# A 64-row token tile in a split-precision feed-forward product: high and low parts side by side in one matmul operand, and that tile taken first

## The chip, the cores and the metric

The kernel runs on one core of one Trainium2 chip. The metric is the device time of one execution in microseconds (us), as the median of several runs. The engines are named as in the profile: PE (TensorE; PEld is its weight load), DVE (VectorE), ACT (ScalarE), POOL (GpSimd), SP (SyncE, which here issues the DMAs).

## The reference, cut to what matters

One inference step of a one-layer encoder over two groups of tokens: a prompt of 1024 frames and a sample of 64 frames of a running stream. Both go through the same layers; the last of them is the one that is changed here:

```python
D_MODEL = 1024
SEQ = 1024          # prompt tokens
DEC_SEQ = 64        # sample tokens
D_FF = 4 * D_MODEL

def ffn(x, g_pre, w1, w2, g_post):
    h = rms_norm(x, g_pre)
    return rms_norm(jnp.square(jax.nn.relu(h @ w1)) @ w2, g_post)

xp = xp + ffn(xp, g_ffn_pre[l], w1[l], w2[l], g_ffn_post[l])
...
xs = xs + ffn(xs, g_ffn_pre[l], w1[l], w2[l], g_ffn_post[l])
```

All data are float32. The weights are 1024 x 4096 (w1) and 4096 x 1024 (w2).

## The kernel before

The tokens are handled as nine tiles: `t` = 0 to 7 are the prompt's, 128 tokens each, and `t` = 8 (`NP`) is the sample's, 64 tokens (`rows_of`, L71; `tok`, L76). `T` is 1088, the columns of all tokens.

Matmuls run in a reduced float32 format. To keep float32 precision each operand is split in a high part (a rounded copy) and a low part (what rounding left), and a product is taken in three passes: high x high, low x high, high x low. `gemm_features` (L174) does so with the weights as stationary operand and the tokens as moving one, `gemm_tokens` (L187) with 128 (or 64) tokens as stationary operand and 512 weight columns as moving one.

`feed_forward` (L1755) goes over the 4096 hidden features in 16 steps of 256, each of them two groups `j` = 0, 1 of 128 features. Steps 1 to 14 are a hardware loop of two steps each, step 15 is written out behind it. Step `s` has these parts:

- PE `up(s)` (L1926): the hidden features of all tokens, two groups of 72 matmuls, into PSUM banks 2 to 7. Then PE `down(s - 1)` (L1934): the product with 256 rows of w2, in 18 units `u`. A unit is one token tile and one half of 512 output columns (`t, half = u // 2, u % 2`), 2 x 3 matmuls into PSUM bank `u % 2`. Unit `u` may start when DVE has added unit `u - 2` to `y` in SBUF (the wait on `y_added`, L1942).
- ACT `step` (L1848): for each `j`, ReLU from PSUM (L1855), the high part of the w1 tile of the next step (`split_hi`, L145), then the high part `fh` of the squares (L1862). At the end, when all 18 units of `down(s - 1)` are done, the high parts of the two w2 tiles. In the last step there is no further w1 tile.
- POOL `split` (L1833): the low part of each weight tile behind its high part (`split_lo`, L151).
- DVE `step` (L1900), an order written out by hand: square and low part of `j` = 0; then the 18 adds of `down(s - 1)`, with `square(s, 1)` behind the second add and `low(s, 1)` behind the fourth:

```python
for u in range(U):
    add(s - 1, u, it)
    if u == 1:
        square(s, 1, it)
    if u == 3:
        low(s, 1, it)
```

Behind the steps comes `down(15)` together with the epilogue (class `Epilogue`, L1292) of each tile in turn: DVE adds the tile's two units; ACT takes the sum of squares (L1354); POOL makes 1/rms in two small operations (L1361, L1363); DVE multiplies (L1377); POOL adds the residual (L1390, `residual`) for the first seven tiles in turn, DVE for the last two; SP stores the tile (L1340). POOL's order is `rstd(t)`, then `residual(t - 1)` (L1434). DVE's order in turn is the adds of tile `t`, then the multiplication of tile `t - 1` (L1915). The sample is the last tile, and its store, of 64 rows, the last one.

Of the kernel before, what the change touches and what calls it, by code (L numbers as in the profile page):

```python
# [22 lines left out]
F32 = mybir.dt.float32  # L23
# [7 lines left out]
P = 128  # L31
# [1260 lines left out]
class Epilogue:  # L1292
# [6 lines left out]

    def __init__(self, c, m, tag, y, x_src, x_dst, g_post, g_pre, trans_bank, late=None, x_room=None, bufs=2):  # L1300
        sem = c.sem
        self.c, self.y, self.x_src, self.x_dst, self.g_post, self.g_pre, self.trans_bank = c, y, x_src, x_dst, g_post, g_pre, trans_bank
        self.bufs = bufs
# [12 lines left out]
        if g_pre is not None:  # L1316
            self.xn_done, self.tr_done, self.hi_done, self.lo_done = (sem(tag + n) for n in ("_xn_done", "_tr_done", "_hi_done", "_lo_done"))
# [14 lines left out]
    def load(self, sync, t):  # L1332

        if t >= 2:
            sync.wait_ge(self.added, t - 1)
        sync.dma_start(self.x[0:rows_of(t), t % 2, :], self.x_src(t)).then_inc(self.x_in[t % 2], 16)

    def store(self, sync, t):
        sync.wait_ge(self.added, t + 1)
        sync.dma_start(self.x_dst(t), self.new[0:rows_of(t), t % self.bufs, :]).then_inc(self.stored[t % self.bufs], 16)  # L1340

# [4 lines left out]
    def square(self, act, t, of_x):  # L1346

        r, n = rows_of(t), self.order(t, of_x)
# [5 lines left out]
        act.activation(self.junk[0:r, :].rearrange("p (b n) -> p b n", b=2), self.new[0:r, t % self.bufs, :].rearrange("p (b n) -> p b n", b=2) if of_x else self.y(t),  # L1354
                       ACT.Square, accum_out=self.ss[0:r, n:n + 1]).then_inc(self.sq_done, 1)

    def rstd(self, pool, t, of_x):

        r, n = rows_of(t), self.order(t, of_x)
        pool.wait_ge(self.sq_done, n + 1)  # L1360
# [4 lines left out]
    def add(self, dve, t):  # L1365

        r, n = rows_of(t), self.order(t, False)
# [9 lines left out]
        dve.scalar_tensor_tensor(out=new, in0=self.y(t), scalar=self.rs[0:r, n:n + 1], in1=self.g[0:r, 0, :].rearrange("p (b n) -> p b n", b=2),  # L1377
                                 op0=ALU.mult, op1=ALU.mult).then_inc(self.normed, 1)
# [6 lines left out]
    def residual(self, eng, t):  # L1385

        r = rows_of(t)
        eng.wait_ge(self.normed, t + 1)
# [3 lines left out]
    def norm(self, dve, t):  # L1392

        r, n = rows_of(t), self.order(t, True)
        dve.wait_ge(self.rs_done, n + 1)
# [9 lines left out]
    def transposes(self, pe, t):  # L1405
        r = rows_of(t)
        pe.wait_ge(self.xn_done, t + 1)
# [6 lines left out]
    def hi(self, act, t):  # L1414
        act.wait_ge(self.tr_done, t + 1)
        act.activation(self.c.hth[:, :, tok(t)], self.psum(t)[:, :, 0:rows_of(t)], ACT.Copy).then_inc(self.hi_done, 1)

    def lo(self, dve, t):
        dve.wait_ge(self.hi_done, t + 1)
        dve.tensor_tensor(self.c.htl[:, :, tok(t)], self.psum(t)[:, :, 0:rows_of(t)], self.c.hth[:, :, tok(t)].bitcast(F32),  # L1420
                          ALU.subtract).then_inc(self.lo_done, 1)
# [333 lines left out]
def feed_forward(c, m):  # L1755
# [16 lines left out]
    e = Epilogue(c, m, "fe", lambda t: y[0:rows_of(t), t, :].rearrange("p (b n) -> p b n", b=2),  # L1772
                 lambda t: c.x2[tok(t), :], lambda t: c.o_y[0, tok(t), :] if t < NP else c.o_ys[0], c.g_ffn_post, None, None, late, bufs=3)
    y_zero, relu_done, sq_done, f_hi, f_lo, b_done, y_added = (sem("f_" + n) for n in ("y_zero", "relu_done", "sq_done", "f_hi", "f_lo", "b_done", "y_added"))
# [3 lines left out]
    BASE = 32  # L1778
    a_done = sem("f_a_done")

# [25 lines left out]
    with nc.Block() as block:  # L1806
# [40 lines left out]
        def _(act):  # L1847
# [24 lines left out]
            for t in range(NT):  # L1872

                act.wait_ge(y_added, BASE + U * (STEPS - 1) + 2 * t + 2)
                e.act_step(act, t)

        @block.vector
        def _(dve):
            def square(s, j, it):
                dve.wait_ge(relu_done, it * 8 + (4 * s + 2 * j + 2))  # L1880
                if s or j:

                    dve.wait_ge(f_lo, it * 4 + (2 * s + j))  # L1883
                dve.tensor_tensor(sq[:, :], relu[:, :], relu[:, :], ALU.mult).then_inc(sq_done, 1)  # L1884

            def low(s, j, it):
                dve.wait_ge(f_hi, it * 4 + (2 * s + j + 1))  # L1887
                dve.tensor_tensor(fl[:, s % 2, j, :], sq[:, :], fh[:, s % 2, j, :].bitcast(F32), ALU.subtract).then_inc(f_lo, 1)

            def add(s, u, it):  # L1890

                t, half = u // 2, u % 2
                r = rows_of(t)
                dve.wait_ge(b_done, it * (2 * U) + (BASE + U * s + u + 1))  # L1894
# [20 lines left out]
            for t in range(NT + 1):  # L1915
# [3 lines left out]
                if t >= 1:  # L1919

                    dve.wait_ge(y_added, BASE + U * (STEPS - 1) + 2 * t)
                    e.dve_step(dve, t - 1)

        @block.tensor
        def _(pe):
# [8 lines left out]
            def down(s, it):  # L1934

                for j in range(2):
                    c.w.wait(pe, b_tile(s, j), off=it * 8)
                pe.wait_ge(f_lo, it * 4 + (2 * s + 2))
                for u in range(U):
                    t, half = u // 2, u % 2  # L1940
                    n = slice(512 * half, 512 * half + 512)
                    pe.wait_ge(y_added, it * (2 * U) + (BASE + U * s + u - 1))  # L1942
                    last = gemm_tokens(pe, ps[0:rows_of(t), u % 2, :], [fh[:, s % 2, j, tok(t)] for j in range(2)], [fl[:, s % 2, j, tok(t)] for j in range(2)],
                                       [c.w.hi[:, b_slot(s, j), n] for j in range(2)], [c.w.lo[:, b_slot(s, j), n] for j in range(2)])
                    last.then_inc(b_done, 1)
# [106 lines left out]
```

## Time and profile before

| what | value |
|---|---|
| median of 3 runs | 1773.6 us (1771.23 to 1778.52) |
| the profiled execution | 1772.79 us, its span 1771.1 us |
| PE busy | 1623.8 us, 92% of the span |
| PE weight loads | 1394.2 us, 79% |
| DVE busy | 901.1 us, 51% |
| ACT busy | 605.1 us, 34% |
| POOL busy | 479.2 us, 27% |
| lines with the matmuls of the feed-forward layer on the chain that ended last | L182 21%, L196 20% of the span |
| granted PE clock over the execution | 0.975 of full |

The feed-forward layer begins at 963.8 us and takes the rest of the span. In the profile "idle before" is the time that an engine stood still just before an instruction, with what released it; the chain that ended last is followed back from the last instruction to what released each step. Matmuls are pipelined: the ends shown for them overlap the next starts, so the distance from start to start is what one costs.

### The profile page before, as it was taken

To read this page: it belongs to the slowest core of one execution; us is meant where nothing else is said; L and a number is where in the kernel's file an instruction comes from. 1 tells how busy PE (TensorE), PEld (TensorE's weight loads), DVE (VectorE), ACT (ScalarE), POOL (GpSimd) and SP (SyncE) were. 2 spreads that over 40 slices of the span, in tenths; PEclk is the share of its full clock that TensorE was granted. 3 is DMA by queue.
4 is the path that set the end of the run, shared out by engine and by line. 5 is a ranking of instruction groups with operands and counts; after the bars stand their busy time and mean duration, and the time that the engine had idled before them with its cause. 6 is when DMAs were issued, how large, how long until landed. Compare 5 with 4: busy or idle time off the path is not lost. (4 is left out here: it accounts for less than half of the span.)

```text
span 1771.1 us, 23157 instructions
## 1 busy us (share of the span) xinstructions
PE 1623.8 (92%) x8451; PEld 1394.2 (79%) x8451; DVE 901.1 (51%) x1532; ACT 605.1 (34%) x1062; POOL 479.2 (27%) x335
## 2 busy tenths in 40 slices
PE   5988999999677888999899999999999999999995
PEld 4975997888455556879777989888888889888884
DVE  7238999911665665540855333434433333434438
ACT  5346676222555574322633211111111111111112
POOL 5133110317533523211213321212112221211116
PEclk9999999999889999999999999999999999999999
DMA  5122211310100004413233211111011111111006
GB/s 196 56 66 67 77 48 51 101 45 1 31 28 27 0 27 131 131 60 108 84 110 105 72 47 37 47 36 47 24 47 47 47 47 36 47 36 47 24 24 178
DMA packets 88191, 108.17 MB, mean 61 GB/s; under 512 B 6081, under 2 KB 65217, under 8 KB 88129
## 3 DMA queue, kind: packets, MB, share of 16 engines
q1 hardware_dynamic: 88128, 107.35, 20.0%
q8 instruction: 38, 0.62, 0.1%
q14 instruction: 25, 0.20, 0.0%
HBM read 88.05 MB, written 19.28 MB: 61 GB/s over the span
## 5 line engine op out<-in xcount | busy, mean ns | idle before, releaser
L151 POOL TENSOR_TENSOR w_lo_ring<-w_raw_ring,w_hi_ring 128x1024 fp32r<-128x1024 f32 (+1 forms) x97 | 238.1, 2466 | 825.2 <-ACT w_hi_ring L145 824.7
L1898 DVE TENSOR_TENSOR f_y<-f_y,ps 128x512 f32<-128x512 f32 (+1 forms) x288 | 195.6, 684 | 257.8 <-PE ps L196 257.8
L182 PE MATMUL ps<-hth,w_hi_ring 128*128 128x384 f32 (+2 forms) x1176 | 268.6, 332 | 4.3 <-PEq L1582 1.8
L182 PE MATMUL ps<-htl,w_hi_ring 128*128 128x384 f32 (+2 forms) x1176 | 266.4, 330 | 0.0
L182 PE MATMUL ps<-hth,w_lo_ring 128*128 128x384 f32 (+2 forms) x1176 | 266.2, 330 | 0.0
L196 PE MATMUL ps<-w_hi_ring,f_fh 128*128 128x512 f32 (+1 forms) x576 | 226.8, 394 | 18.8 <-DVE f_y L1898 18.8
L196 PE MATMUL ps<-w_hi_ring,f_fl 128*128 128x512 f32 (+1 forms) x576 | 224.9, 391 | 0.0
L196 PE MATMUL ps<-w_lo_ring,f_fh 128*128 128x512 f32 (+1 forms) x576 | 224.4, 390 | 0.0
L182 PEld LDWEIGHTS ps<-hth,w_hi_ring 128*128 128x128 f32 (+1 forms) x1176 | 203.4, 189 | 8.7 <-issue 5.8
L182 PEld LDWEIGHTS ps<-htl,w_hi_ring 128*128 128x128 f32 (+1 forms) x1176 | 203.1, 189 | 0.6
L182 PEld LDWEIGHTS ps<-hth,w_lo_ring 128*128 128x128 f32 (+1 forms) x1176 | 202.7, 188 | 0.6
L145 ACT ACTIVATE w_hi_ring<-w_raw_ring 128x1024 fp32r<-128x1024 f32 (+1 forms) x91 | 94.4, 1054 | 287.9 <-PE ps L196 265.1
L1884 DVE TENSOR_TENSOR f_sq<-f_relu 128x1088 f32<-128x1088 f32 x32 | 55.7, 1739 | 196.9 <-ACT f_relu L1855 196.9
L196 PEld LDWEIGHTS ps<-w_hi_ring,f_fh 128*128 128x128 f32 (+1 forms) x576 | 104.6, 182 | 51.8 <-DVE f_y L1898 27.4
L1855 ACT ACTIVATE f_relu<-ps 128x768 f32<-128x768 f32 x64 | 36.5, 622 | 281.5 <-PE ps L182 281.5
L196 PEld LDWEIGHTS ps<-w_lo_ring,f_fh 128*128 128x128 f32 (+1 forms) x576 | 104.7, 182 | 26.5
L196 PEld LDWEIGHTS ps<-w_hi_ring,f_fl 128*128 128x128 f32 (+1 forms) x576 | 104.7, 182 | 24.8
L961 DVE TENSOR_SCALAR_CACHE_REDUCE p_junk<-mask,p_cand 128x384 uint8<-128x384 f32 (+5 forms) x162 | 113.4, 760 | 1.1
L1262 PE MATMUL ps<-h_pt,h_v 128*64 128x256 f32 (+1 forms) x320 | 73.9, 381 | 11.6 <-ACT h_pt L1132 11.4
L800 ACT ACTIVATE p_same<-mask,p_cand 128x896 bf16<-128x896 f32 (+1 forms) x62 | 67.4, 1090 | 45.7 <-DVE p_cand L974 45.7
L1211 DVE CUSTOM_DVE_ANT_0 h_s<-ps,mask 128x128 f32<-128x128 f32 (+8 forms) x72 | 52.0, 723 | 60.8 <-PE ps L1280 59.0
L1262 PEld LDWEIGHTS ps<-h_pt,h_v 128*64 128x64 f32 x320 | 43.3, 144 | 43.3 <-issue 14.1
(236 smaller groups left out, 2544.2 us busy)
## 6 DMA issues: line engine op xcount, KB each, us to landing
w_raw_ring<-in_w SPq DMA_DIRECT2D x64, 512.0 KB, 3.9
w_raw_ring<-in_w_in SPq DMA_DIRECT2D x24, 512.0 KB, 4.0
n_xin<-in_x_prompt SPq DMA_DIRECT2D x8, 512.0 KB, 5.8
w_raw_ring<-in_w_o SPq DMA_DIRECT2D x8, 512.0 KB, 4.3
oe_x<-in_x_prompt SPq DMA_DIRECT2D x8, 512.0 KB, 4.4
x<-oe_new SPq DMA_DIRECT2D x8, 512.0 KB, 5.0
me_x<-x SPq DMA_DIRECT2D x8, 512.0 KB, 4.2
x<-me_new SPq DMA_DIRECT2D x8, 512.0 KB, 4.9
```

Source lines behind the costliest of these rows:

```text
L145: act.activation(self.hi[:, slot, 0:width], self.raw[:, g % 2, 0:width], ACT.Copy).then_inc(self.hi_done, 1)
L151: pool.tensor_tensor(self.lo[:, slot, 0:width], self.raw[:, g % 2, 0:width], self.hi[:, slot, 0:width].bitcast(F32), ALU.subtract).then_in ...
L182: last = pe.matmul(c.ps[0:width, bank + b, 0:size], part[:, slot, k * width:(k + 1) * width], x[:, k, o:o + size], start=(k == 0 and n == ...
L196: last = pe.matmul(out, x[k], w[k], start=(k == 0 and n == 0), stop=(k == len(xh) - 1 and n == 2))
L800: act.activation(same[:, x, 0:LIM[SEL[j]]], sc, ACT.Sign, bias=cand[:, j:j + 1].bitcast(F32), accum_out=count[:, j:j + 1]).then_inc(signed, 1)
L961: dve.tensor_scalar(junk[0:sc.shape[0], x % 2, 0:sc.shape[1]], sc, against(j), None, op, ALU.add, accum_out=col(count, j)).then_inc(counte ...
L1211: dve.tensor_tensor_reduce(out=s.rearrange("p (b n) -> p b n", b=n), in0=ps[0:r, 2 * (u % 2):2 * (u % 2) + n, 0:LIM[i] // n], in1=c.mask[0 ...
L1262: last = pe.matmul(ps[0:HD, 6 + i // 4, a % 512:a % 512 + end - a], vs[:, j, h], pt[:, j, a:end], start=(j == 0), stop=(j == i))
L1855: act.activation(dst, src, ACT.Relu).then_inc(relu_done, 1)
L1884: dve.tensor_tensor(sq[:, :], relu[:, :], relu[:, :], ALU.mult).then_inc(sq_done, 1)
L1898: dve.tensor_tensor(out, out, ps[0:r, u % 2, :], ALU.add).then_inc(y_added, 1)
```

## The change

The second product's sample tile is taken in another form, in three parts.

The operand: `fh` and `fl` become views of one tile `fhl`, in which the sample's 64 high columns are followed at once by its 64 low columns (`fls`). A matmul of the sample takes these 128 columns as its stationary operand: rows 0 to 63 of the result are the high part's product, rows 64 to 127 the low part's. Two passes (with the high and with the low part of w2) replace three, so a sample unit has 4 matmuls for 6. The low part is now made by two DVE instructions, of 1024 and of 64 columns.

The order: `TURN` puts the sample tile first in `down` and in the DVE adds (units 0 and 1), and in the epilogue (`turn` of `Epilogue`). The places of `square(s, 1)` and `low(s, 1)` between the adds stay.

The end: the two halves of the sample's sum lie in different partitions. ACT copies the lower one (64 x 1024) to `part`, DVE adds it to the upper one behind the fourth add of `down(15)`, and then the epilogue of the sample goes on. The last tile of the epilogue, and the last store, is now prompt tile 7 with 128 rows.

```diff
-    fh = m.put("f_fh", [P, 2, 2, T], F32R)
-    fl = m.put("f_fl", [P, 2, 2, T], F32R)
+    TURN = [NP] + list(range(NP))
+    fhl = m.put("f_fhl", [P, 2, 2, 2 * T], F32R)
+    fh, fl, fls = fhl[:, :, :, 0:T], fhl[:, :, :, T + DEC:2 * T], fhl[:, :, :, T:T + DEC]
...
+    part = m.put("f_part", [DEC, D])
...
             for t in range(NT):
 
                 act.wait_ge(y_added, BASE + U * (STEPS - 1) + 2 * t + 2)
+                if t == 0:
+                    act.activation(part[:, :], y[DEC:P, NP, :], ACT.Copy).then_inc(low_out, 1)
+                    act.wait_ge(low_added, 1)
                 e.act_step(act, t)
...
             def low(s, j, it):
                 dve.wait_ge(f_hi, it * 4 + (2 * s + j + 1))
-                dve.tensor_tensor(fl[:, s % 2, j, :], sq[:, :], fh[:, s % 2, j, :].bitcast(F32), ALU.subtract).then_inc(f_lo, 1)
+                dve.tensor_tensor(fl[:, s % 2, j, :], sq[:, 0:SEQ], fh[:, s % 2, j, 0:SEQ].bitcast(F32), ALU.subtract).then_inc(f_lo, 1)
+                dve.tensor_tensor(fls[:, s % 2, j, :], sq[:, SEQ:T], fh[:, s % 2, j, SEQ:T].bitcast(F32), ALU.subtract).then_inc(f_lo, 1)
 
             def add(s, u, it):
 
-                t, half = u // 2, u % 2
-                r = rows_of(t)
+                t, half = TURN[u // 2], u % 2
+                r = P
...
                 if t >= 1:
 
+                    if t == 1:
+                        dve.wait_ge(low_out, 1)
+                        dve.tensor_tensor(y[0:DEC, NP, :], y[0:DEC, NP, :], part[:, :], ALU.add).then_inc(low_added, 1)
+                        dve.wait_ge(low_added, 1)
                     dve.wait_ge(y_added, BASE + U * (STEPS - 1) + 2 * t)
                     e.dve_step(dve, t - 1)
...
                 for u in range(U):
-                    t, half = u // 2, u % 2
+                    t, half = TURN[u // 2], u % 2
                     n = slice(512 * half, 512 * half + 512)
                     pe.wait_ge(y_added, it * (2 * U) + (BASE + U * s + u - 1))
...
+                    if t == NP:
+                        for j in range(2):
+                            for i, w in enumerate((wh, wl)):
+                                last = pe.matmul(ps[:, u % 2, :], fhl[:, s % 2, j, SEQ:T + DEC], w[j], start=(j == 0 and i == 0), stop=(j == 1 and i == 1))
+                    else:
+                        last = gemm_tokens(pe, ps[:, u % 2, :], [fh[:, s % 2, j, tok(t)] for j in range(2)], [fl[:, s % 2, j, tok(t)] for j in range(2)], wh, wl)
                     last.then_inc(b_done, 1)
```

## Rows read from the trace of the kernel before

**Rows 1.** Busy time in a stretch: us, PE, PEld, DVE, ACT, POOL, clock, DMA share, GB/s
```profile
1250.00:1350.00 100.00, 98.13 (x509) 87.52 (x508) 38.21 (x44) 16.83 (x20) 19.56 (x8) 1.00 0.15 42
```
**Rows 2.** The chain in order of time, 1150 to 1215: start us, us, what
```profile
1160.84 19.42 PE ps L196 x84
```
**Rows 3.** Timeline of PE, 1253 to 1263: start us, us, what, [idle before <-releaser]
```profile
1253.85 0.39 PE L196 MATMUL ps<-w_hi_ring,f_fh 128*128 128x512 f32 x1
...
1259.09 0.39 PE L196 MATMUL ps<-w_lo_ring,f_fh 128*128 128x512 f32 x1
1260.41 0.50 PE L196 MATMUL ps<-w_hi_ring,f_fh 128*128 128x512 f32 x1 [0.93 <-DVE f_y L1898]
```
**Rows 4.** Timeline of DVE, 1250 to 1352, the same stretch
```profile
1256.79 0.69 DVE L1898 TENSOR_TENSOR f_y<-f_y,ps 128x512 f32<-128x512 f32 x1 [0.67 <-PE ps L196]
1257.40 2.35 DVE L1884 TENSOR_TENSOR f_sq<-f_relu 128x1088 f32<-128x1088 f32 x1
1259.68 1.27 DVE L1898 TENSOR_TENSOR f_y<-f_y,ps 128x512 f32<-128x512 f32 x2
1260.93 1.29 DVE L1888 TENSOR_TENSOR f_fl<-f_sq,f_fh 128x1088 fp32r<-128x1088 f32 x1
```
**Rows 5.** Timeline of ACT, the same stretch
```profile
1255.08 1.06 ACT L145 ACTIVATE w_hi_ring<-w_raw_ring 128x1024 fp32r<-128x1024 f32 x1
```
**Rows 6.** Timeline of POOL, the same stretch
```profile
1256.21 2.40 POOL L151 TENSOR_TENSOR w_lo_ring<-w_raw_ring,w_hi_ring 128x1024 fp32r<-128x1024 f32 x1 [9.43 <-ACT w_hi_ring L145]
```
**Rows 7.** Waits, 900 to 1703: who <- whom: us, times, longest
```profile
PE ps L196 <- DVE f_y L1898: 13.1, 14, 0.9
```
**Rows 8.** Timelines of DVE, ACT and POOL in `down(14)`, the last step
```profile
1708.18 1.28 DVE L1888 TENSOR_TENSOR f_fl<-f_sq,f_fh 128x1088 fp32r<-128x1088 f32 x1
...
1711.84 0.69 DVE L1898 TENSOR_TENSOR f_y<-f_y,ps 128x512 f32<-128x512 f32 x1 [0.69 <-PE ps L196]
...
1707.80 1.99 ACT L145 ACTIVATE w_hi_ring<-w_raw_ring 128x1024 fp32r<-128x1024 f32 x2
...
1708.93 5.17 POOL L151 TENSOR_TENSOR w_lo_ring<-w_raw_ring,w_hi_ring 128x1024 fp32r<-128x1024 f32 x2 [24.90 <-ACT w_hi_ring L145]
```
**Rows 9.** Timelines of POOL and DVE, first step: two POOL instructions and one of DVE
```profile
983.31 5.97 POOL L151 TENSOR_TENSOR w_lo_ring<-w_raw_ring,w_hi_ring 128x1024 fp32r<-128x1024 f32 x2 [9.43 <-ACT w_hi_ring L145]
...
984.79 2.24 DVE L1888 TENSOR_TENSOR f_fl<-f_sq,f_fh 128x1088 fp32r<-128x1088 f32 x1 [1.18 <-ACT f_fh L1862]
```
**Rows 10.** Timelines of ACT, POOL and DVE in the epilogue, from 1726
```profile
1730.28 1.06 ACT L1354 ACTIVATE fe_junk<-f_y 128x1024 bf16<-128x1024 f32 x1 [20.49 <-DVE f_y L1898]
...
1731.79 0.55 POOL L1363 TENSOR_TENSOR fe_rs<-fe_ms,neg_half 128x1 f32<-128x1 f32 x1
...
1735.03 2.41 POOL L1390 TENSOR_TENSOR fe_new<-fe_new,fe_x 128x1024 f32<-128x1024 f32 x1
...
1737.53 1.05 POOL L1361 TENSOR_SCALAR fe_ms<-fe_ss 128x1 f32<-128x1 f32 x1
...
1739.17 2.40 POOL L1390 TENSOR_TENSOR fe_new<-fe_new,fe_x 128x1024 f32<-128x1024 f32 x1
...
1763.36 1.23 DVE L1390 TENSOR_TENSOR fe_new<-fe_new,fe_x 128x1024 f32<-128x1024 f32 x1
```
**Rows 11.** DMA issues, 1763 to 1767.5, then 1767.6 to 1771.2: KB, us to landing
```profile
o_y<-fe_new SPq DMA_DIRECT2D x2, 512.0 KB, 3.7
...
o_ys<-fe_new SPq DMA_DIRECT2D x1, 256.0 KB, 2.9
```
**Rows 12.** Busy time of stretches with an idle PE and behind them, columns as Rows 1
```profile
687.20:689.10 1.90, 0.00 (x0) 0.00 (x0) 1.57 (x1) 1.90 (x3) 1.79 (x1) 1.00 0.90 347
689.10:692.00 2.90, 2.86 (x13) 2.40 (x14) 2.90 (x3) 0.81 (x2) 0.00 (x0) 1.00 1.02 315
962.00:963.80 1.80, 0.00 (x0) 0.01 (x1) 0.69 (x1) 0.60 (x1) 0.17 (x1) 1.00 0.00 0
963.80:967.00 3.20, 3.19 (x12) 3.20 (x13) 0.00 (x0) 0.00 (x0) 3.20 (x1) 0.51 0.69 165
```

More of the change, by code:

```diff
@@ L1292, with __init__ @@
 class Epilogue:
-    def __init__(self, c, m, tag, y, x_src, x_dst, g_post, g_pre, trans_bank, late=None, x_room=None, bufs=2):
+    def __init__(self, c, m, tag, y, x_src, x_dst, g_post, g_pre, trans_bank, late=None, x_room=None, bufs=2, turn=range(NT)):
         sem = c.sem
         self.c, self.y, self.x_src, self.x_dst, self.g_post, self.g_pre, self.trans_bank = c, y, x_src, x_dst, g_post, g_pre, trans_bank
-        self.bufs = bufs
+        self.bufs, self.turn = bufs, turn
         self.x = (x_room or m).put(tag + "_x", [P, 2, D])
@@ L1346, in square @@
     def square(self, act, t, of_x):
-        r, n = rows_of(t), self.order(t, of_x)
+        r, n = rows_of(self.turn[t]), self.order(t, of_x)
         if n >= 1:
@@ L1353, in square @@
             act.wait_ge(self.added, t + 1)
-        act.activation(self.junk[0:r, :].rearrange("p (b n) -> p b n", b=2), self.new[0:r, t % self.bufs, :].rearrange("p (b n) -> p b n", b=2) if of_x else self.y(t),
+        act.activation(self.junk[0:r, :].rearrange("p (b n) -> p b n", b=2), self.new[0:r, t % self.bufs, :].rearrange("p (b n) -> p b n", b=2) if of_x else self.y(self.turn[t]),
                        ACT.Square, accum_out=self.ss[0:r, n:n + 1]).then_inc(self.sq_done, 1)
     def rstd(self, pool, t, of_x):
-        r, n = rows_of(t), self.order(t, of_x)
+        r, n = rows_of(self.turn[t]), self.order(t, of_x)
         pool.wait_ge(self.sq_done, n + 1)
@@ L1365, in add @@
     def add(self, dve, t):
-        r, n = rows_of(t), self.order(t, False)
+        r, n = rows_of(self.turn[t]), self.order(t, False)
         if t == 0:
@@ L1376, in add @@
         new = self.new[0:r, t % self.bufs, :].rearrange("p (b n) -> p b n", b=2)
-        dve.scalar_tensor_tensor(out=new, in0=self.y(t), scalar=self.rs[0:r, n:n + 1], in1=self.g[0:r, 0, :].rearrange("p (b n) -> p b n", b=2),
+        dve.scalar_tensor_tensor(out=new, in0=self.y(self.turn[t]), scalar=self.rs[0:r, n:n + 1], in1=self.g[0:r, 0, :].rearrange("p (b n) -> p b n", b=2),
                                  op0=ALU.mult, op1=ALU.mult).then_inc(self.normed, 1)
@@ L1385, in residual @@
     def residual(self, eng, t):
-        r = rows_of(t)
+        r = rows_of(self.turn[t])
         eng.wait_ge(self.normed, t + 1)
@@ L1392, in norm @@
     def norm(self, dve, t):
-        r, n = rows_of(t), self.order(t, True)
+        r, n = rows_of(self.turn[t]), self.order(t, True)
         dve.wait_ge(self.rs_done, n + 1)
@@ L1405, in transposes @@
     def transposes(self, pe, t):
-        r = rows_of(t)
+        r = rows_of(self.turn[t])
         pe.wait_ge(self.xn_done, t + 1)
@@ L1415, in hi @@
         act.wait_ge(self.tr_done, t + 1)
-        act.activation(self.c.hth[:, :, tok(t)], self.psum(t)[:, :, 0:rows_of(t)], ACT.Copy).then_inc(self.hi_done, 1)
+        act.activation(self.c.hth[:, :, tok(t)], self.psum(t)[:, :, 0:rows_of(self.turn[t])], ACT.Copy).then_inc(self.hi_done, 1)
     def lo(self, dve, t):
         dve.wait_ge(self.hi_done, t + 1)
-        dve.tensor_tensor(self.c.htl[:, :, tok(t)], self.psum(t)[:, :, 0:rows_of(t)], self.c.hth[:, :, tok(t)].bitcast(F32),
+        dve.tensor_tensor(self.c.htl[:, :, tok(t)], self.psum(t)[:, :, 0:rows_of(self.turn[t])], self.c.hth[:, :, tok(t)].bitcast(F32),
                           ALU.subtract).then_inc(self.lo_done, 1)
@@ L1770, in feed_forward @@
     sq = m.put("f_sq", [P, T])
+    part = m.put("f_part", [DEC, D])
     m.at = max(m.at, late.at + 4 * 3 * D)
     e = Epilogue(c, m, "fe", lambda t: y[0:rows_of(t), t, :].rearrange("p (b n) -> p b n", b=2),
-                 lambda t: c.x2[tok(t), :], lambda t: c.o_y[0, tok(t), :] if t < NP else c.o_ys[0], c.g_ffn_post, None, None, late, bufs=3)
+                 lambda t: c.x2[tok(t), :], lambda t: c.o_y[0, tok(t), :] if t < NP else c.o_ys[0], c.g_ffn_post, None, None, late, bufs=3, turn=TURN)
     y_zero, relu_done, sq_done, f_hi, f_lo, b_done, y_added = (sem("f_" + n) for n in ("y_zero", "relu_done", "sq_done", "f_hi", "f_lo", "b_done", "y_added"))
```

14 lines of the change are left out of this document (6 added, 8 removed).

## The prediction

> **What bounds the kernel now.** I read three views of the feed-forward stage, in this order. The busy table says who has no time to spare: in 100 us PE works 98.1 us, DVE 38, ACT 17 and POOL 20, and PE's clock is at its upper level, 2.4 GHz [rows 1]. So a matmul less is time less, unless PE then waits. The table of waits says what PE does in the missing 2%: between 900 and 1703 us it waits 14 times for a DVE add, 0.9 us each, and for nothing else in the steps [rows 7]. That is once in each of `down(0)` to `down(13)`. The chain shows that such a wait is on the path: from the release on, 84 matmuls run without a break for 19.42 us, 0.231 us each [rows 2]; 84 are the 14 units 4 to 17. So a `down` has two parts: its first four units and what ends the wait, and then a block that nothing shortens unless its own matmuls do.
>
> What ends the wait is seen when the four engines' timelines are laid side by side, in a `down` that begins at 1253.85 [rows 3]. ACT has the high part of the next w1 tile at 1256.14 [rows 5]. POOL begins its low part at 1256.21 and is done at 1258.61 [rows 6]. DVE ends its second add at 1257.48 and starts `square(s, 1)` at 1257.40, but that takes 2.35 us, to 1259.75; uncontended instructions of the same size and with two operands in SBUF take 1.29 us [rows 4]. It ends 1.14 us after POOL does: it has waited for POOL. Add 2 is queued behind it and, with add 3, runs from 1259.68 in 1.27 us [rows 4], so add 2 is done at about 1260.37, and PE's unit 4 starts at 1260.41 [rows 3]. Without the wait it would have started at 1259.09 + 0.23 = 1259.32.
>
> **The change part by part.** The sum is made against the profiled execution, 1772.8 us (its span of 1771.1 and 1.7 around it, which stay), 0.8 below the median of 1773.6.
>
> Fewer matmuls. Each sample unit loses two, so each `down` loses 4 x 0.23 = 0.92 us of PE, and 16 of them 14.7 us. This is the whole gain that there is to have. The 128 columns for 64 as stationary operand I cost at nothing: the prompt units have 128 and their matmuls cost the same 0.23.
>
> Sample first, `down(0)` to `down(13)`. The four saved matmuls lie in units 0 and 1, ahead of the wait. Start to start: add 1 comes 0.92 us earlier, at 1255.87, and ends at 1256.56; the square can be issued at about 1256.5. POOL starts at 1256.21 as before, since its chain (end of `up`, ReLU, high part) knows nothing of the sample [rows 5, 6]. POOL is still first, by 0.3 us. The square then still ends 1.14 us behind POOL, at 1259.75, add 2 at 1260.37, and unit 4 starts at 1260.41. Before it PE now stands for 0.93 + 0.92 = 1.85 us. Behind it come the same 14 prompt units as before, 84 matmuls [rows 2]. Gain: 0 in each of these 14, where 12.9 us were saved.
>
> Low part in two. DVE's cost falls by about 1 ns a column (0.69 us for 512, 1.29 for 1088 [rows 4]), which leaves some 0.15 us for the start of an instruction, so the second one adds 0.15 to 0.2 us. It delays add 4 from about 1262.1 to 1262.3, end 1263.0; unit 6 needs it at 1260.41 + 12 x 0.23 = 1263.2. It is hidden, with 0.2 us to spare; without that cover it would cost at most 14 x 0.2 = 2.8 us.
>
> `down(14)`, the last step, has no w1 tile and so no POOL instruction ahead of the square. All of DVE and ACT moves 0.92 us forward with the adds. The low part moves from 1708.18 to 1707.3 and its 1024 columns end at 1708.5. ACT's two w2 tiles move from 1707.80 to 1706.9; POOL, which began at 1708.93, is ready at 1708.0 [rows 8]. So POOL stands ready before the 64-column instruction is issued. Row for such a meeting: in the first step POOL has two instructions in 5.97 us; DVE's low part is issued at 984.79, inside the first, and ends at 987.03, so it had its turn between the two [rows 9]. Who waits goes ahead of the other's second instruction. So POOL goes first, and the 64 columns wait 2.4 us [rows 6], to about 1711.1. Add 4 is queued behind them and ends at about 1711.75; unit 6 starts there. Before, add 6 began at 1711.84 [rows 8], which is unit 6's start plus its 1.38 us plus 0.2 to the add: 1710.26. Cost: +1.5 us. If instead DVE goes first, unit 6 starts 0.9 us early: -0.9. I take +1.5.
> The Trainium skill (SBUF — State Buffer, Who interferes with whom) says that a DVE instruction with two SBUF inputs and a POOL instruction that reads SBUF exclude each other, and that issue order decides who blocks. POOL's is issued half a microsecond ahead of the 64-column one, so the rule gives +1.5 as well; a rule by which DVE's queue kept its turn would give -0.9.
>
> The end, `down(15)` with the epilogue. Before, ACT's sum of squares of the first tile starts at 1730.28, right behind the tile's second add [rows 10]. Now it also waits for two more units (2 x 1.37), for the DVE add of the two halves (64 x 1024, priced by 1.23 [rows 10]), and saves 0.92: 1730.28 + 2.74 + 1.23 - 0.92 = 1733.33. The copy to `part` starts with the second add and takes about 1.06; two prompt units hide it. From there: ACT 1.25, POOL 0.27 + 0.55, to 1735.4; DVE multiplies to 1736.75, and POOL's next small operation is held behind it as in the row of 1.05, then 0.55 more: the first residual starts at 1737.4 and not at 1735.03 [rows 10]. +2.3 us. From the first residual to the second are 4.14 us (1735.03, 1739.17 [rows 10]), against 2.8 us of matmuls for a tile, so the rest of the epilogue is POOL and DVE in turn and passes the delay on in full. Between: PE must stand some 3.3 us for add 4 of this `down`, since DVE waits for the first tile. Its clock may then fall; a tile's 12 matmuls at half clock are 5.1 us against a period of 4.14, so one tile could lose up to 1 us. I take 0.
>
> The last store is 512 KB for 256 KB: 3.7 for 2.9 us to landing [rows 11]. +0.8.
>
> Sum: 0 (fourteen downs) + 1.5 + 2.3 + 0.8 = +4.6, 1777.4 us. Bounds from the open terms: -0.9 for +1.5, +1 for the clock in the end, 0 to +2.8 for the low part: +2.2 to +8.4, 1775.0 to 1781.2.
>
> **The rivals.**
> A, the gain is kept. If the square came before POOL's instruction, it would end at about 1257.8, add 2 at about 1258.9 at the latest and unit 4 would hardly wait; then each of the 14 gains its 0.92 and perhaps part of the old 0.93. Time: 1777.4 - 12.9 = 1764.5, down to 1758 with half of the old waits. For it: only 0.3 us separate the two starts. Against: both are fixed to the end of `up`, and the same 0.3 holds in each step.
> B, slower: PE's clock. The wait before unit 4 doubles to 1.85 us. In the trace PE stands 1.8 us at 962 to 963.8 and the clock is at 0.51, the lower level of 1.2 GHz, for the next 3.2 us; but behind a stand of 1.9 us at 687.2 it stays at 1.00 [rows 12]. So such a stand is at the edge. Each fall costs about half of 3.2, 1.6 us. It decides the sign that can be measured from the fourth fall of 14 on: 4 give 1777.4 + 6.4 = 1783.8, 7 give 1788.6, all 14 give 1799.8. Against: the stand at 962 came behind small transposes, that at 687 between dense matmuls, as here; and waits of 0.93 never brought it down.
> The Trainium skill (TensorE: Matmul & The Clock Gate, A second HAM failure mode: psum-queue depth-cycling) tells of a kernel whose clock swung because PE stood briefly and often for its PSUM banks, which is what this wait is; by it B would come true, while the trace of before, with 14 such waits, shows none.
> C, the 64-column instruction goes ahead of POOL: 1775.0, inside the forecast.
> D, the change doesn't do what it says: a matmul with 128 columns is dearer on PE than with 64. The rows exclude it; both cost 0.23.
>
> **How the numbers follow.** Forecast with its bounds (C in it) 0.74; A 0.08; B 0.14, half of it below 1790; something else 0.04. The predicted time is 1777.4. The range goes from 1770 to 1789: it holds the forecast with its bounds, a few falls of the clock, and the case that a few steps gain. The measurement can tell about 0.5% (8.9 us) from no change: faster means below 1764.7, slower above 1782.5. Faster: A, mostly, 0.07. Slower: B nearly whole and a little of the rest, 0.15. Same: 0.78.
>
> **What the profile after would show.** The waits of PE for the DVE add: 14 of about 1.8 us, 25 us in total for 13; PE's matmuls fewer by 64 and yet the same distance from the start of one `down` to the next; the square still at 2.3 us; in `down(14)` a PE wait of about 2.5 us and a 64-column instruction of 2.4 us; the first residual of POOL 2.3 us later against the start of `down(15)`. I am wrong if the square of the steps falls to 1.3 us (A), or if the granted clock in the steps is below 1.00 (B).

## The result, and the profile after

The changed kernel takes 1781.54 us (median; 1774.28 to 1783.76), and the kernel before, run beside it, 1775.47 us (1770.07 to 1779.72). The ratio is 1.0029, with a 95% interval of 1.002 to 1.0039, or about 5.1 us more. The forecast was 4.6 us more, and by its bound of 0.5% the two can't be told from each other; 20 runs of each do tell them apart, just. The time itself is 4.1 us above the forecast 1777.4: inside the range, but a little above 1781.2, the upper end of what the sum's open terms allowed. 2.7 of the 4.1 us are the base, since the sum starts from 1772.8 and the kernel before has a median of 1775.47 here. The profiled execution after has a span of 1776.3 us against 1771.1 before. The page of the kernel after begins, in its parts on the span and on busy time (us, share of the span, instructions):

```profile
span 1776.3 us, 23050 instructions
## 1 busy us (share of the span) xinstructions
PE 1616.4 (91%) x8387; PEld 1395.8 (79%) x8387; DVE 920.0 (52%) x1565; ACT 605.8 (34%) x1063; POOL 479.4 (27%) x335
```

PE's records are 64 fewer, as the diff says, and the span is longer all the same. Two views of the steps show why. First the busy table of the stretch of [rows 1], then the waits between 900 and 1703 us of [rows 7] (who waits for whom, us in total, times, longest):

```profile
1250.00:1350.00 100.00, 96.73 (x501) 87.27 (x501) 40.29 (x48) 16.82 (x20) 19.53 (x8) 1.00 0.15 43
```
```profile
PEld ps L196 <- DVE f_y L1904: 33.3, 28, 2.1
...
PE ps L196 <- DVE f_y L1904: 22.8, 14, 1.7
```

PE is busy for 96.73 us of 100 and not 98.13, at an unchanged clock of 1.00, and the same 14 waits now take 22.8 us for 13.1. (The upper row is that of the weight loads: 28 waits, where the kernel before has 14 of 19.0 us in sum. It is needed below.) What the four removed matmuls of a `down` gave, PE stands in front of unit 4 (a "stand" is a stretch in which PE is idle and waits). The timelines of the `down` that answers to [rows 3 to 6] show who sets the end of that stand (start us, us, what, idle before and its releaser), PE first, then DVE, ACT and POOL:

```profile
1254.15 0.39 PE L1957 MATMUL ps<-w_hi_ring,f_fhl 128*128 128x512 f32 x1
...
1258.64 0.39 PE L196 MATMUL ps<-w_lo_ring,f_fhl 128*128 128x512 f32 x1
1260.70 0.73 PE L196 MATMUL ps<-w_hi_ring,f_fhl 128*128 128x512 f32 x2 [1.67 <-DVE f_y L1904]
```
```profile
1256.18 0.69 DVE L1904 TENSOR_TENSOR f_y<-f_y,ps 128x512 f32<-128x512 f32 x1 [0.23 <-PE ps L1957]
1256.79 3.26 DVE L1889 TENSOR_TENSOR f_sq<-f_relu 128x1088 f32<-128x1088 f32 x1
1259.97 1.27 DVE L1904 TENSOR_TENSOR f_y<-f_y,ps 128x512 f32<-128x512 f32 x2
1261.22 1.23 DVE L1893 TENSOR_TENSOR f_fhl<-f_sq,f_fhl 128x1024 fp32r<-128x1024 f32 x1
1262.37 0.22 DVE L1894 TENSOR_TENSOR f_fhl<-f_sq,f_fhl 128x64 fp32r<-128x64 f32 x1
```
```profile
1255.37 1.06 ACT L145 ACTIVATE w_hi_ring<-w_raw_ring 128x1024 fp32r<-128x1024 f32 x1
```
```profile
1256.51 2.39 POOL L151 TENSOR_TENSOR w_lo_ring<-w_raw_ring,w_hi_ring 128x1024 fp32r<-128x1024 f32 x1 [9.43 <-ACT w_hi_ring L145]
```

POOL begins at 1256.51, the square at 1256.79, 0.28 us behind it. The square's record begins 0.9 us earlier against the start of the `down` and is longer by the same, 3.26 us for 2.35. Its end, 1260.05, is 1.15 us behind POOL's, as it was 1.14 before. Unit 4 starts 6.55 us behind the first matmul of the `down`, and 6.56 before [rows 3]. PE's and POOL's timelines show the same in all of `down(0)` to `down(13)` of both kernels: POOL begins 2.36 or 2.37 us behind the first matmul, and unit 4 starts 6.55 to 6.57 us behind it.

For the whole stage I cut both traces at events that both have, read from the timelines: the start of the stage's first PE matmul, the first DVE add of `down(0)` and of `down(14)`, POOL's first and last residual, and the end of the span. The start of the stage lies between 961 and 968 us in the profiled executions of this study, in work that no edit touches, so lengths are counted from it. Spans are given to 0.1 us, so the length of a stage is good to about that.

| us | before | after | difference |
|---|---|---|---|
| one step, mean of 14 | 49.78 | 49.72 | -0.06 (14 of them: -0.8) |
| first add of `down(14)` to the first residual | 31.53 | 37.50 | +6.0 |
| first residual to last | 24.82 | 24.81 | 0.0 |
| last residual to the end | 11.25 | 11.22 | 0.0 |
| whole stage | 807.3 | 812.0 | +4.7 |

The first add of each `down` comes 0.5 us earlier than before, since unit 0 is shorter; that is in the +6.0 and goes off again in the part ahead of it. So 14 `down`s gave 0.8 us, and the last step and the start of the epilogue took 5.5.

Of the last step, the timelines of DVE, POOL and PE and the busy table (columns as Rows 1) after:

```profile
1707.17 1.22 DVE L1893 TENSOR_TENSOR f_fhl<-f_sq,f_fhl 128x1024 fp32r<-128x1024 f32 x1
1708.31 2.39 DVE L1894 TENSOR_TENSOR f_fhl<-f_sq,f_fhl 128x64 fp32r<-128x64 f32 x1
1710.62 1.27 DVE L1904 TENSOR_TENSOR f_y<-f_y,ps 128x512 f32<-128x512 f32 x2
```
```profile
1707.75 5.19 POOL L151 TENSOR_TENSOR w_lo_ring<-w_raw_ring,w_hi_ring 128x1024 fp32r<-128x1024 f32 x2 [23.99 <-ACT w_hi_ring L145]
```
```profile
1711.35 0.80 PE L196 MATMUL ps<-w_hi_ring,f_fhl 128*128 128x512 f32 x2 [2.08 <-DVE f_y L1904]
```
```profile
1712.50:1715.50 3.00, 3.00 (x9) 2.35 (x8) 0.69 (x1) 0.00 (x0) 0.44 (x1) 0.54 0.00 0
1715.50:1719.00 3.50, 3.50 (x17) 2.85 (x17) 1.65 (x3) 0.00 (x0) 0.00 (x0) 1.00 0.00 0
```

The 64-column instruction, 0.22 us in the steps, takes 2.39 us here, behind POOL; add 4 is queued behind it and PE waits 2.08 us for that. Then the granted clock is 0.54, the lower level of 1.2 GHz, until about 1715: from 1711.35 PE starts eleven matmuls in 4.20 us, where eleven behind the stand of the step shown above take 2.63 (1260.70 to 1263.33), so about 1.5 us are lost. From the first add of `down(14)` to that of `down(15)` are 27.74 us for 24.70: +3.0, where +1.5 was forecast.

### The profile page after: what moved, and what is told of

Read it like the earlier page. It is cut to its first block and busy times, and to the rows that moved or that the text cites. A ratio compares the mean times of both kernels' runs of the same rounds, so it can differ in the third digit from the quotient of the medians.

```text
span 1776.3 us, 23050 instructions
## 1 busy us (share of the span) xinstructions
PE 1616.4 (91%) x8387; PEld 1395.8 (79%) x8387; DVE 920.0 (52%) x1565; ACT 605.8 (34%) x1063; POOL 479.4 (27%) x335
## 5 line engine op out<-in xcount | busy, mean ns | idle before, releaser
L196 PE MATMUL ps<-w_hi_ring,f_fhl 128*128 128x512 f32 x1024 | 322.9, 397 | 31.6 <-DVE f_y L1904 31.6
L1904 DVE TENSOR_TENSOR f_y<-f_y,ps 128x512 f32<-128x512 f32 x288 | 195.9, 686 | 244.3 <-PE ps L196 135.2
L196 PEld LDWEIGHTS ps<-w_hi_ring,f_fhl 128*128 128x128 f32 x1024 | 191.6, 190 | 83.5 <-DVE f_y L1904 44.7
L196 PE MATMUL ps<-w_lo_ring,f_fhl 128*128 128x512 f32 x512 | 201.2, 393 | 0.0
L1889 DVE TENSOR_TENSOR f_sq<-f_relu 128x1088 f32<-128x1088 f32 x32 | 68.3, 2134 | 194.4 <-ACT f_relu L1857 194.4
L196 PEld LDWEIGHTS ps<-w_lo_ring,f_fhl 128*128 128x128 f32 x512 | 97.0, 189 | 20.9
L1240 PE MATMUL ps<-ident,h_s 128*128 128x128 f32 (+2 forms) x312 | 51.3, 292 | 26.1 <-DVE h_s L1224 23.8
L619 POOL TENSOR_TENSOR h_kl<-kt,h_kh 64x1344 fp32r<-64x1344 f32 x14 | 43.1, 3079 | 98.8 <-ACT h_qs L1154 97.0
```

What stands on the lines that cost most here:

```text
L196: last = pe.matmul(out, x[k], w[k], start=(k == 0 and n == 0), stop=(k == len(xh) - 1 and n == 2))
L619: pool.tensor_tensor(self.kl[64 * n:64 * n + 64, hh, :], k, self.kh[r, hh, :].bitcast(F32), ALU.subtract).then_inc(self.lo.sem, 1)
L1240: last = pe.transpose(ps[0:k, 4 + q % 2, x * r:(x + 1) * r], sm[0:r, u % 3, j * P:j * P + k], c.ident[0:r, 0:r])
L1904: dve.tensor_tensor(out, out, ps[0:r, u % 2, :], ALU.add).then_inc(y_added, 1)
```

## Experiments

Theory P is that of the prediction: in the steps the end of PE's stand is fixed by POOL's w1 instruction, and what is saved ahead of it is lost. Its rivals are F, that the sample's two passes save nothing wherever they stand, and O, that the order alone costs something. For the loss in the last step, L says that POOL passes the short DVE instruction, and K that the two-part low part costs by itself. E says that the addition of the halves delays the epilogue. "Stage" below is the difference in the length of the stage to the kernel before, from the profiled execution (+4.7 after); a ratio is timed against the kernel before.

### The sample last

```
-    TURN = [NP] + list(range(NP))
+    AT = 8
+    TURN = list(range(AT)) + [NP] + list(range(AT, NP))
```
The copy to `part` moves to `t == AT`, the addition to `t == AT + 1`, and `part` lies over a piece of the operand `fhl` that `down(15)` doesn't read.

> The changed kernel with the sample tile last again, in the downs and in the epilogue; two passes and the two-instruction low part stay. Theory P (what is saved ahead of PE's unit 4 is lost, since POOL's w1 instruction fixes that unit's start; what is saved behind it is kept): the 14 waits go back from 1.6 to 0.93 us and each of these downs is 0.92 us shorter than before the change, -12.9 us. In down(14) the 64-column instruction is passed by POOL again, +2.2 - 0.9, with the clock falling perhaps 1.6 more; the addition of the two halves now comes at the very end, +2.9. Together -7 to -9 us against the kernel before, ratio about 0.9955. Rival F (the two-pass form saves no PE time, wherever it stands, since 128 stationary columns or its further work cost what it saves): 0 to +5 us, ratio 1.000 to 1.003, and start to start of two downs as before.

Measured: ratio 0.9962 (0.9951 to 0.9973), stage -5.9 us, a step 49.04 us against 49.78 before and 49.72 after. The waits of the steps are back at the value of before (waits, 1000 to 1687, of the sample-last kernel):

```profile
PEld ps L196 <- DVE f_y L1906: 18.9, 14, 1.4
PE ps L196 <- DVE f_y L1906: 13.0, 14, 0.9
PEld ps L1959 <- DVE f_y L1906: 4.8, 14, 0.4
```

So the operand does save PE time where nothing waits behind it: P holds, F falls. But it is 0.74 us a step and not 0.92, and the stage gains 5.9 us where 7 to 9 were expected. The third row says where most of the rest went, and PE's timeline at the end of a `down` shows it:

```profile
1275.34 0.39 PE L1959 MATMUL ps<-w_lo_ring,f_fhl 128*128 128x512 f32 x1
1275.60 0.50 PE L1959 MATMUL ps<-w_hi_ring,f_fhl 128*128 128x512 f32 x1
1275.94 0.39 PE L1959 MATMUL ps<-w_lo_ring,f_fhl 128*128 128x512 f32 x1
```

From 1275.34 to 1275.94 two matmuls start in 0.60 us where two take 0.46: 0.14 of the 0.18 us. A unit of four matmuls lasts 0.92 us; the bank that the next unit needs is free only when DVE's add of the unit before the short one is done, and that add starts some 0.4 us behind the last matmul's start and takes 0.69. The unit behind a short one waits for the rest, here at its weight load. The end is dearer, 14.09 us behind the last residual and not 11.25: the addition of the halves stands at the very end there, where nothing hides it.

### The sample fifth

The same edit with `AT = 4`.

> The changed kernel with the sample tile fifth (units 8 and 9) in the downs and in the epilogue. Theory P: its four saved matmuls lie behind unit 4, so the 14 downs are 0.92 us shorter each, -12.9; down(14) +1.3, with a fall of the clock +1.6 more; the addition of the halves lies in the POOL-bound part of the epilogue, +1.2 to +2.3; the bigger last load and store +1.2. Together -6.5 to -9 us against the kernel before, ratio about 0.9955. Rival F (no PE time saved anywhere): +2 to +5 us.

Measured: ratio 0.9971 (0.9959 to 0.9983), stage -4.5 us, a step 49.05 us, the first residual as early as with the sample last (32.98 for 33.09), the end 11.24. But the residuals take 29.07 us from first to last and not 24.82, 4.25 more, where 1.2 to 2.3 were expected. DVE, which adds the banks, waits in the middle of the epilogue for the copy and the addition of one tile, and PE with it (its longest stand there, of this kernel's PE timeline):

```profile
1748.64 1.22 PE L196 MATMUL ps<-w_hi_ring,f_fhl 128*128 128x512 f32 x2 [5.23 <-DVE f_y L1906]
```

The epilogue is a chain of POOL and DVE in turn, so the place of the addition decides its price: 4.25 us in the middle, 2.8 at the end. A small part of the 4.25 is PE's clock. It was at 0.50 from 1736.7 to 1740.0, behind a stand of 1.99 us, and DVE was idle 0.59 us for PE's banks just ahead of the addition (DVE's timeline, 1740.70). Without these 0.6 us the middle is still the dearer place.

### The order alone

Three passes on 64 columns, `f_fh` and `f_fl` and one low-part instruction as before, `part` left out; only the sample first.

> The kernel before with the sample tile first, three passes and one low-part instruction kept. Theory P: the 14 waits stay at 0.93 us, since units 0 and 1 keep their six matmuls; down(14) as before; only the last tile's bigger load and store are new, +0.8 to +1.2 us, ratio 1.0006. Rival O (the order alone makes the changed kernel slower, by what it does to the end): +3 to +5 us, ratio 1.002 to 1.003.

Measured: ratio 1.0005 (0.9991 to 1.0019), stage -0.5 us, a step 49.75 us, 14 waits of 12.6 us in sum. Every part of the stage stands as before to within 0.1 us: O falls. The costs of the change come from its operand and its addition, not from the turn.

### The 64 columns ahead of the 1024

```
-                dve.tensor_tensor(fl[:, s % 2, j, :], sq[:, 0:SEQ], ...).then_inc(f_lo, 1)
                 dve.tensor_tensor(fls[:, s % 2, j, :], sq[:, SEQ:T], ...).then_inc(f_lo, 1)
+                dve.tensor_tensor(fl[:, s % 2, j, :], sq[:, 0:SEQ], ...).then_inc(f_lo, 1)
```

> The changed kernel with the two low-part instructions exchanged: 64 columns first, 1024 behind. Theory L (POOL's waiting instruction goes ahead of DVE's second one): now POOL can only come behind the 1024 columns, as both DVE instructions are issued before POOL is ready. The PE wait in down(14) of 2.1 us goes to under 0.3, the clock doesn't fall there, together 3.5 to 4 us faster than the changed kernel, that is +1 to +1.7 us against the kernel before. Rival K (the 2.4 us of the 64-column instruction come from its small size or its writing beside the high part): it stays at 2.4 us in its new place or the wait stays at about 2 us, time as the changed kernel, +5 us. The 14 other waits: both expect 1.6 us.

Measured: ratio 1.0009 (0.9997 to 1.002), stage +0.9 us for +4.7. The last step, DVE then POOL:

```profile
1709.47 0.22 DVE L1893 TENSOR_TENSOR f_fhl<-f_sq,f_fhl 128x64 fp32r<-128x64 f32 x1
1709.61 1.22 DVE L1894 TENSOR_TENSOR f_fhl<-f_sq,f_fhl 128x1024 fp32r<-128x1024 f32 x1
```
```profile
1710.04 5.41 POOL L151 TENSOR_TENSOR w_lo_ring<-w_raw_ring,w_hi_ring 128x1024 fp32r<-128x1024 f32 x2 [23.99 <-ACT w_hi_ring L145]
```

POOL now becomes ready inside the long instruction, when the short one is over, so it has neither to pass: both keep their price. PE has no wait for an add in this `down`; two weight loads have one, of up to 0.4 us. From the first add of `down(14)` to the first residual it takes 33.76 us for 37.50, 3.74 less. That is the stand of 2.08 us and the 1.5 us at the lower clock, nearly whole. L holds. K falls: the same two instructions cost nothing as long as POOL can't come between them.

### No addition of the halves

The copy to `part`, the addition and their waits are left out, so this kernel leaves out the product of the sample's low part.

> The changed kernel without the copy of the sample's lower half and its addition (left out: the product of the sample's low part, so the sample's output is less precise); nothing else changed. Theory E (the addition holds up the first tile of the epilogue, and with it all): the first residual on POOL comes about 3 us earlier against the start of the last down, and the time is 2.5 to 3.5 us below the changed kernel's, +1.5 to +2.7 against the kernel before. Rival Q (the epilogue is bound by POOL from its first free moment, or by the last tile's bigger load and store, so the addition is hidden): within 1 us of the changed kernel, +4 to +5.

Measured: ratio 1.0014 (0.9997 to 1.0032), stage +1.7 us. To the first residual it takes 34.31 us for 37.50: copy and addition cost 3.2 us there. The last step keeps its 27.74 us, the residuals take 24.78 as before, and the end is 0.2 us longer (11.40). PE stands 1.34 us ahead of the third tile for 3.27 in the kernel after, and its clock stays at 1.00 there. E holds.

### The square one place earlier, in both kernels

```
-                    if u == 1:
+                    if u == 0:
                         square(s, 1, it)
```
If P is right, the square ahead of POOL's instruction must take away the wait in either kernel. Its rival W says that the wait is DVE's own work between add 1 and add 4, whatever POOL does.

> The kernel before with the same single edit, square(s, 1) behind the first add. Theory P: add 0 ends 0.17 us before POOL's instruction is ready, so the square goes first, takes 1.3 us, and the 14 waits of 0.93 us vanish: -13 to -15 us, ratio 0.992. The margin is so small that the square might come second; then nothing changes for the better and add 1 is late as well, +0 to +10 us. Rival W: waits stay, within 3 us of the kernel before.

> The changed kernel with square(s, 1) behind DVE's first add instead of the second. Theory P: the square is then issued about 0.6 us ahead of POOL's w1 instruction, takes 1.3 us and not 3.2, and POOL waits instead. Of PE's 1.6 us wait for add 2 a wait of some 0.5 us for add 1 is left; each of the 14 downs becomes 1.3 to 1.5 us shorter than in the changed kernel, -18 to -21 us, that is -13 to -16 us against the kernel before, ratio about 0.992. Rival W (the wait is the two instructions' own work on DVE between add 1 and add 4, whatever POOL does): the work is the same, only moved by one add, so PE's wait stays above 1 us and the time within 5 us of the changed kernel's.

Measured, in the kernel before: ratio 0.9922 (0.9892 to 0.9951), stage -10.1 us, a step 48.94 us. In the kernel after: 0.9939 (0.9919 to 0.9959), -9.8 us, 48.50 us. DVE and POOL in a `down` of the kernel before with the early square:

```profile
1250.74 1.29 DVE L1884 TENSOR_TENSOR f_sq<-f_relu 128x1088 f32<-128x1088 f32 x1
```
```profile
1250.91 3.39 POOL L151 TENSOR_TENSOR w_lo_ring<-w_raw_ring,w_hi_ring 128x1024 fp32r<-128x1024 f32 x1 [9.43 <-ACT w_hi_ring L145]
```

Now the square is 0.17 us ahead, takes its 1.29 us, and POOL is the one that is held, 3.39 us for 2.40. POOL has time. The waits of PE for the add are gone from the steps of both kernels; only its weight loads show some of up to 0.6 us. So the cause of the wait in the steps is shown by taking it away in two kernels, by nothing but the order of two instructions. W falls: DVE's work is the same, and what went is the 1.1 and 2.0 us by which the square was held. A step of the kernel after gains 1.22 us and one of the kernel before 0.84, since the wait after was the longer one. Both gains of the stage are below what was expected (10.1 us for 13 to 15, and 9.8 for 13 to 16). The steps gave 11.8 of these in the kernel before, and 1.7 went again in its last step, where PE stands 1.36 us.

The last step of the kernel after pays more for it. DVE, POOL, PE, and the busy table behind the stand:

```profile
1691.98 2.71 DVE L1893 TENSOR_TENSOR f_fhl<-f_sq,f_fhl 128x1024 fp32r<-128x1024 f32 x1
1694.62 2.35 DVE L1894 TENSOR_TENSOR f_fhl<-f_sq,f_fhl 128x64 fp32r<-128x64 f32 x1
```
```profile
1691.21 5.69 POOL L151 TENSOR_TENSOR w_lo_ring<-w_raw_ring,w_hi_ring 128x1024 fp32r<-128x1024 f32 x2 [23.07 <-ACT w_hi_ring L145]
```
```profile
1697.63 1.22 PE L196 MATMUL ps<-w_hi_ring,f_fhl 128*128 128x512 f32 x2 [3.57 <-DVE f_y L1904]
```
```profile
1697.60:1699.60 2.00, 1.97 (x5) 1.58 (x6) 0.57 (x1) 0.00 (x0) 0.00 (x0) 0.50 0.00 0
```

With the square earlier, ACT and so POOL come to the w2 tiles of the last step earlier, ahead of both low-part instructions. Each of them has to let a POOL instruction pass, PE stands 3.57 us and then runs at the lower clock: to the first residual it takes 40.34 us.

### Sample last, square early, 64 columns first

The three edits together, on the kernel after.

> Two passes, the sample last, square(s, 1) behind the first add, and the 64-column instruction ahead of the 1024-column one. Theory P adds up: -12.9 (matmuls saved where PE is the bound), -13 to -15 (the old waits), -1 in the last step, +2.9 at the end: -24 to -27 us against the kernel before, ratio 0.985 to 0.987, and no wait of PE over 0.3 us in the downs. If the parts don't add (a next bound behind the wait, such as low(s, 1) behind POOL's instruction): -8 to -20.

Measured: ratio 0.9932 (0.9906 to 0.9958), stage -13.4 us, where 24 to 27 were expected. A step is 48.28 us, 1.50 shorter than before, for 1.85 or more expected. That is 5 us or more of the miss: the operand gave 0.74 us a step in the sample-last kernel and not 0.92, the early square 0.84 in the kernel before and not 0.93 or more. Nearly 6 us more are the last step again, 36.34 us to the first residual for 31.53 before, where 1 us less was expected. POOL is there at 1689.63, ahead of both, the 64 columns take 1.71 us and the 1024 columns 3.39, and PE stands 3.57 us. The order of the two was a cure only as long as POOL came late enough.

### Holding ACT in the last step

```
+                if s == STEPS - 1:
+                    act.wait_ge(f_lo, 2 * STEPS)
                 for j in range(2):
                     c.w.split_hi(act, b_tile(s, j), b_slot(s, j), off=it * 8)
```
On the kernel before with the early square: ACT, and so POOL, begin the last w2 tiles when DVE's low part is done.

> The kernel before with square(s, 1) behind the first add, and in the last step ACT begins the high parts of the w2 tiles only when DVE has done the low part. The first edit alone gave 0.9922, though in down(14) the low part of 1088 columns was held 1.5 us behind POOL and PE stood 1.36 us. Theory L: with the second edit POOL comes behind; the distance from the first add of down(14) to the first residual goes from 33.2 back to about 31.7 us, the steps stay at 48.95: 1.5 us less than with the first edit alone, ratio 0.991. Rival: ACT's and POOL's w2 work, now later, is late for down(15) and PE waits there: no gain or a loss of up to 5 us.

Measured: ratio 0.9931 (0.9913 to 0.9949), stage -11.8 us; 31.65 us to the first residual for 33.21 without the hold. The trace shows the 1.6 us that were expected; the timed ratio doesn't tell the two kernels apart.

### Both best parts

On the kernel after: sample last, square early, 64 columns first, the hold, and in the last `down` the sample with three passes, so that its halves can be added while the prompt's tiles run.

```
+            act.wait_ge(y_added, BASE + U * (STEPS - 1))
+            act.activation(part[:, :], y[DEC:P, NP, :], ACT.Copy).then_inc(low_out, 1)
             for t in range(NT):
...
-                    if t == NP:
+                    if t == NP and s < STEPS - 1:
```

> Two passes with the sample last, square(s, 1) behind the first add, 64 columns ahead of 1024, and two edits more: ACT holds the w2 tiles back in the last step as in the run beside it; and the halves are copied and added at the start of down(15), where the sample has three passes, so that nothing is added at the end. Measured on the version without the last two: steps 48.29 us, 36.3 us from the first add of down(14) to the first residual, 14.1 from the last residual on POOL to the end. Theory (each of these is its own and they add): steps 48.3, 31 to 31.5, and 11.2: 8 us less than that version, about 1756, ratio 0.988 to 0.990, and 7 to 9 us below the run beside it. If the distance to the first residual stays above 34, something other than POOL's w2 instructions holds the low part there.

Measured: median 1753.38 us against 1777.32 of the kernel before beside it, ratio 0.9874 (0.9858 to 0.9889); stage -21.5 us. A step takes 48.29 us, to the first residual 31.01, the end 11.18: each as expected, and the time is 2.6 us better. The busy table of 100 us of its steps, and DVE in its last step:

```profile
1200.00:1300.00 100.00, 100.00 (x511) 89.12 (x511) 39.01 (x52) 18.91 (x23) 23.75 (x9) 1.00 0.14 42
```
```profile
1688.25 0.22 DVE L1898 TENSOR_TENSOR f_fhl<-f_sq,f_fhl 128x64 fp32r<-128x64 f32 x1
1688.39 1.22 DVE L1899 TENSOR_TENSOR f_fhl<-f_sq,f_fhl 128x1024 fp32r<-128x1024 f32 x1
```

The table shows PE without idle time in the steps, and nothing passes the low part. Against the kernel before with the early square and the hold, which has the same order but the old operand, a step is 0.64 us shorter (48.93), 9.0 us over 14, and the stage 9.7. The medians, timed side by side, differ by 10.0 us. That is what the change's operand is worth once it stands where nothing takes it back.

## Why the prediction was right, and where its sizes were off

**The bound.** That POOL's w1 instruction fixes the start of unit 4, and that four matmuls saved ahead of it give nothing, held: 6.55 us for 6.56, and -0.8 us over 14 steps. Even these 0.8 us lie behind the wait: from the start of unit 4 to the next `down` PE takes 43.17 us for 43.22, means of 14. What makes that stretch shorter isn't shown. The earlier square and the sample-last kernel show the mechanism from both sides.

**The wait of 1.85 us.** It was 1.67 in the `down` shown, and 1.63 in the mean of the 14 (22.8 us). The last matmul ahead of it starts 4.49 us behind the start of the `down`, 5.24 before: 0.75 us less, not 0.92. The short units gave the rest back at unit 2: PE's weight loads wait for an add 28 times in the steps and not 14. The step's error is that it priced the saved matmuls by their number alone and never asked whether a unit of 0.92 us is long enough for its bank to come free.

**The low part in two.** Expected were 0.15 to 0.2 us, hidden. From the start of the low part to that of add 4 it takes 1.28 us (1261.22 to 1262.50) and took 1.21 (1260.93 [rows 4] to 1262.14): 0.07 us more, and PE has no wait for add 4 in the steps. Hidden, as said, and smaller.

**The last step.** POOL passed the 64-column instruction: 2.39 us, as reckoned. The Trainium skill (SBUF — State Buffer, Who interferes with whom) says that such a pair exclude each other and that issue order decides. The trace agrees, with POOL ready at 1707.75 and the short instruction held to 1710.70. PE's wait was 2.08 us for about 2.5. What the sum took at nothing is the clock behind it: 0.54 for some 3.3 us, about 1.5 us lost. The mechanism is rival B's, and it came once in the steps, at the one wait of 2.08 us, and at none of the 14 of up to 1.7. The prediction gave it room in the 14 `down`s and in the epilogue, and forgot this place. The term was +1.5 and is +3.0. Rival C, the 64 columns ahead of POOL, is excluded by the 2.39 us.

**The epilogue.** From the first matmul of `down(15)` to the first residual it takes 10.87 us for 8.39: +2.5, for 2.3. ACT's sum of squares comes at 1736.16 behind an addition of 1.21 us that starts at 1734.92. PE stands 3.27 us ahead of the third tile as foreseen, and its granted clock does fall, to 0.50 from 1740 to 1745 us, but from the first residual to the last it still takes 24.81 us: a tile's matmuls take 2.8 us of a period of 4.14, so the loss is caught up. Taking 0 was right: without the addition the clock doesn't fall there, and the residuals take 24.78 us all the same.

**The last store.** Forecast +0.8, measured 0. The 512 KB land in 2.6 us, by the issues of DMA at the end of the kernel after; the 3.7 us of [rows 11] were two stores in a row. The step took a price from a row of two transfers. A small part came back by another way: the last tile's `x` is now 512 KB too, and DVE waits 0.35 us for it:

```profile
1771.96 1.23 DVE L1390 TENSOR_TENSOR fe_new<-fe_new,fe_x 128x1024 f32<-128x1024 f32 x1 [0.35 <-DMA fe_x<-x]
```

**The sum.** Forecast 0 + 1.5 + 2.3 + 0.8 = 4.6; by the trace -0.8 + 3.0 + 2.5 + 0 = 4.7. That the sum is nearer than its terms is luck: the clock's 1.5 us too little and the store and the steps' 1.6 too much cancel. The mechanism of the steps, of POOL's turn and of the addition is not. Rival A is excluded by the square's 3.26 us, D by the sample-last kernel, and B in its own place, since the clock in the steps is 1.00.

**What stays open.** The clock's share of the +3.0 can be read from two runs beside PE's rows. The sample-last and the sample-fifth kernel have the same wait at the same place, 1.94 and 1.95 us, and keep a clock of 1.00; from the first add of `down(14)` to that of `down(15)` they take 26.25 and 26.15 us for 27.74. That is 1.5 us less, of which 0.14 is the shorter wait. What isn't settled is what makes PE's clock fall. The first two views are of the sample-last kernel (PE's timeline, then the busy table):

```profile
1703.49 0.74 PE L196 MATMUL ps<-w_hi_ring,f_fhl 128*128 128x512 f32 x2 [1.94 <-DVE f_y L1906]
```
```profile
1703.40:1706.40 3.00, 2.91 (x13) 2.37 (x14) 1.32 (x3) 0.00 (x0) 1.71 (x1) 1.00 0.00 0
```

The length of the stand alone doesn't decide it. In the sample-fifth kernel the clock fell behind a stand of 1.99 us in the epilogue. In the kernel before, PE stands 2.20 us between matmuls of 512 columns some way ahead of the layer, longer than the 2.08, and the clock behind it stays at 1.00 (on to 692 by [rows 12]):

```profile
685.56 0.47 PE L1547 MATMUL ps<-o_wh,hth 128*128 128x512 f32 x1 [2.20 <-POOL o_wl L151]
```
```profile
685.50:687.20 1.70, 1.62 (x6) 1.05 (x6) 0.99 (x1) 1.70 (x2) 0.57 (x1) 1.00 1.02 359
```

Nor does the kind of work ahead decide it, as the prediction supposed of the stands at 962 and 687. The same kernel stands 1.83 us behind small transposes at 796.3 too, as long as at 962, and keeps its clock there (1.00 from 798.1 to 801.5 in the busy table).

## What to carry to other kernels

Before counting what fewer matmuls save, find what ends the next wait behind them. A saving ahead of a point that another engine fixes only makes the wait longer. The same saving behind that point, or with the fixing instruction out of the way, is time. Here the order of two instructions on DVE was worth 10 us, and the change's operand, which lost 5 where it was put, was worth another 10 with the wait gone. Where an instruction shares its memory with another engine, splitting it opens a gap for that engine, and the end of a loop, where the neighbours are others, has to be looked at by itself.

## What the runs showed of the hardware

- Between two DVE instructions with both operands in SBUF that stand back to back, a POOL instruction that waits goes first: 64 columns took 2.39 us for 0.22. A square of 1088 columns (1.29 us alone) that POOL held ended 1.15 us behind POOL's end. The other way round POOL was held, 3.39 us for 2.40.
- DVE's adds from PSUM kept 0.69 us beside the same POOL instructions.
- PE's clock fell behind a stand of 2.08 us (0.54 for some 3.3 us) and was at 0.50 behind stands of 1.99 (sample fifth), 3.27 and 3.57 us. It didn't fall behind 14 stands of up to 1.7 us, behind one of 1.94 us, nor behind one of 2.20 us in the kernel before.
- With two PSUM banks in turn, a unit of four matmuls (0.92 us) was too short: the unit behind it lost about 0.15 us to the wait for its bank (two matmuls started in 0.60 us for 0.46).
- A store of 512 KB landed in 2.6 us alone, and in 3.7 us as one of two [rows 11].
